# A decoder step of two mixers on eight cores: the bias of two of four mixing banks is written into PSUM by ScalarE instead of being added by a matmul of each tile

**Profiler page.** One profiled execution on the slowest core, in us unless ns is written; L12 is line 12 of the kernel. 1 busy time (PEld: TensorE's weight loads), 2 busy tenths in 40 slices (PEclk: granted clock), 3 DMA queues, 4 the chain that ended last, 5 costly groups with the idle time before them and its releaser, 6 DMA issues.

```text
span 1235.5 us, 25041 instructions; the slowest of 8 cores (1222.2 to 1235.5 us)
## 1 busy us (share of the span) xinstructions
PE 1195.9 (97%) x8880; PEld 656.5 (53%) x8880; DVE 846.0 (68%) x1474; ACT 733.9 (59%) x1404; POOL 649.0 (53%) x789
## 2 busy tenths in 40 slices
PE   4999999999899999999999999999999999999997
PEld 2656665666444445444465666666644444554443
DVE  3488887777595268636577777877769515875487
ACT  3679888888423366531368888888842435763300
POOL 5276676677512546662036677667760255567500
PEclk9999999999999999999999999999999999999999
DMA  9387877877948930399446777888685694008512
GB/s 209 52 149 146 166 150 148 171 161 131 209 143 103 166 71 2 59 152 182 119 112 140 142 160 132 169 171 184 149 177 131 115 160 79 1 1 133 107 68 77
DMA packets 103784, 157.39 MB, mean 127 GB/s; under 512 B 66544, under 2 KB 68592, under 8 KB 103664
## 3 DMA queue, kind: packets, MB, share of 16 engines
q0 software_dynamic: 27504, 95.58, 42.6%
q1 hardware_dynamic: 76160, 60.21, 21.2%
HBM read 192.73 MB, written 27.00 MB: 178 GB/s over the span
## 4 chain that ended last, share of the span: by engine, by line
PE 81%; DMA 7%; DVE 5%; ACT 2%; issue 2%; POOL 2%; SPq 0%; DVEq 0%; ACTq 0%; POOLq 0%
PE PS L305 81%; DMA ARENA<-xp 2%; DMA ARENA<-ARENA 2%; DMA XT<-ARENA 1%; DVE ARENA L1147 1%; DVE ARENA L1144 1%; DVE ARENA L1157 1%; ACT L685 1%; POOL ARENA L1478 1%; DMA WH<-wia 1%; DMA ARENA<-s 1%; DMA WBIG<-woa 1%; ACT ARENA L761 0%; DVE ARENA L1032 0%; DVE ARENA L1160 0%
## 5 line engine op out<-in xcount | busy, mean ns | idle before, releaser
L305 PE MATMUL PS<-XT,WH 128*128 128x512 bf16 x2560 | 588.9, 380 | 5.9 <-ACT ARENA L815 2.2
L305 PEld LDWEIGHTS PS<-XT,WH 128*128 128x128 bf16 x2560 | 243.1, 98 | 275.9 <-issue 12.0
L305 PE MATMUL PS<-WBIG,OT 128*128 128x512 bf16 x1024 | 228.2, 381 | 4.6 <-DMA WBIG<-woa 2.3
L305 PEld LDWEIGHTS PS<-WBIG,OT 128*128 128x128 bf16 x1024 | 99.1, 98 | 123.2 <-issue 8.6
L685 ACT ACT_TABLE_LOAD x108 | 138.6, 1283 | 2.9 <-PEq L141 1.1
L1167 DVE SCALAR_TENSOR_TENSOR ARENA<-ARENA,PS 128x512 f32<-128x512 f32 (+1 forms) x80 | 46.6, 591 | 128.8 <-ACT ARENA L816 128.8
L305 PE MATMUL PS<-WH,XT 128*128 128x128 bf16 x2048 | 129.7, 219 | 0.6 <-issue 0.6
L305 PEld LDWEIGHTS PS<-WH,XT 128*128 128x128 bf16 x2048 | 119.6, 98 | 4.8 <-issue 0.7
L1478 POOL TENSOR_TENSOR ARENA<-ARENA,GB 128x512 bf16<-128x512 f32 (+1 forms) x68 | 86.6, 1302 | 66.0 <-DVE ARENA L1194 66.0
L305 PE MATMUL PS<-WBIG,XT 128*128 128x512 bf16 x512 | 112.8, 379 | 0.0
L1429 POOL TENSOR_TENSOR ARENA<-ARENA 128x4 f32<-128x4 f32 x64 | 39.2, 613 | 134.2 <-DVE ARENA L1032 134.2
(11 more groups left out here) (163 smaller groups left out, 1897.6 us busy)
## 6 DMA issues: line engine op xcount, KB each, us to landing
WH<-wia POOLq DMA_DIRECT2D x64, 512.0 KB, 8.9
ARENA<-s SPq DMA_DIRECT2D x32, 512.0 KB, 6.2
sso<-ARENA POOLq DMA_DIRECT2D x32, 512.0 KB, 5.9
WH<-wuz POOLq DMA_DIRECT2D x32, 512.0 KB, 9.2
ARENA<-xp SPq DMA_DIRECT2D x24, 512.0 KB, 6.1
WBIG<-woa POOLq DMA_DIRECT2D x32, 256.0 KB, 5.3
WBIG<-wv POOLq DMA_DIRECT2D x16, 512.0 KB, 12.0
WBIG<-wob POOLq DMA_DIRECT2D x16, 512.0 KB, 8.5
```

What stands on the lines that cost most here:

```text
L305: return pe.matmul(out, lhsT=lhsT, rhs=rhs, start=start, stop=stop, skip_group_check=True)
```

**Old kernel.**

| | us |
|---|---|
| median of 3 runs | 1243.63 |
| lowest to highest of them | 1232.68 to 1425.09 |
| the profiled execution's own time | 1236.58 |
| its span, slowest core | 1235.5 |
| its spans over the eight cores | 1222.2 to 1235.5 |
| TensorE busy | 1195.9 (97%) |
| VectorE busy | 846.0 (68%) |
| ScalarE busy | 733.9 (59%) |
| GpSimd busy | 649.0 (53%) |
| TensorE's share of the chain that ended last | 81% |
| granted TensorE clock, the eight cores | 0.995 to 0.999 |

**Computes.**

```python
def chunk_gmlp_branch(x, w_in, lnv_g, lnv_b, w_s, b_s, w_out):
    proj = x @ w_in                                           # (B, L, 3*E_B), E_B = 2048
    u, v = jnp.split(jax.nn.gelu(proj[..., :2 * E_B]), 2, axis=-1)
    z = proj[..., 2 * E_B:]
    v = layer_norm(v, lnv_g, lnv_b)
    vc = ...reshape(bsz, n_chunks, CHUNK_B, N_GROUPS_B, GROUP_B)      # 128-chunks, 16 groups of 128
    w_causal = jnp.where(jnp.tril(ones(128, 128)), w_s, 0.0)  # (G, C, C)
    mixed = jnp.einsum('gts,bnsgc->bntgc', w_causal, vc) + b_s.T[None, None, :, :, None]
    out = u * mixed * jax.nn.silu(z)
    return out @ w_out, v
```

**Change tried.** A new function `bias_tiles` has TensorE make the bias tiles of banks 6 and 7 once a pass, ahead of the `v` stage, and VectorE copies them into the SBUF buffers BIAS, which lie in LNB. For the pass's first tile the values still lie in the banks, and the mixing matmuls accumulate on them. For tiles 1 to 7 a new function `bias_again` has ScalarE copy BIAS from SBUF into the two banks, after it has emptied them (`mix_out`), and the mixing matmuls accumulate on what it wrote. Banks 4 and 5, and the sample tile, keep their bias matmul. The load of the second layer norm's bias into LNB waits until the last of these copies. The norm of `v` is left as it was, on VectorE.

```diff
-            "aln ars axb agu ath agv amix "
+            "aln ars axb agu ath agv amix apb "
+        BIAS = [LNB[:, 0:512], LNB[:, 512:1024]]
 # TensorE
+            def bias_tiles(p):
+                for j in (2, 3):
+                    take(4 + j, "vrr", 5 + 2 * p + j)
+                    mm(bank(4 + j), LL[:, j * 128:(j + 1) * 128], RR[:, (j % 2) * 512:(j % 2 + 1) * 512], True, True).then_inc(S["prr"], 1)
+
             def mix(p, n):
...
                 for j in range(16 // gpb):
-                    take(4 + j, *(("vmo", VMO[tt, j]) if (tt, j) in VMO else ("amix", AMO[tt, j])))
+                    done = ("vmo", VMO[tt, j]) if (tt, j) in VMO else ("amix", AMO[tt, j])
+                    there = ti < 8 and j >= 2
+                    if there and n:
+                        pe.wait_ge(S["apb"], 14 * p + 2 * n + j - 3)
+                        owner[4 + j] = done
+                    else:
+                        take(4 + j, *done)
                     for g in range(j * gpb, (j + 1) * gpb):
...
-                        mm(bank(4 + j, tw, 128, (g % gpb) * tw), ng[g // 4][0:tw, (g % 4) * 128:(g % 4 + 1) * 128], wt, g % gpb == 0, False)
-                    if ti < 8:
+                        ins = mm(bank(4 + j, tw, 128, (g % gpb) * tw), ng[g // 4][0:tw, (g % 4) * 128:(g % 4 + 1) * 128], wt,
+                                 not there and g % gpb == 0, there)
+                    if ti < 8 and not there:
                         ins = mm(bank(4 + j), LL[:, j * 128:(j + 1) * 128], RR[:, (j % 2) * 512:(j % 2 + 1) * 512], False, True)
-                    else:
+                    elif ti == 8:
                         ins = mm(bank(4 + j), LLS[:, j * 128:(j + 1) * 128], RRS[:], False, True)
...
+                bias_tiles(p)
                 for n in range(NT[p]):
                     v_rows(p, n)
 # ScalarE
+            def bias_again(p, n):
+                if n == 1:
+                    a.wait_ge(S["vrr"], 8 + 2 * p)
+                for j in (2, 3):
+                    a.activation(out=bank(4 + j), in_=BIAS[j - 2], func=AF.Copy)._wait_ge(S["amix"], AMO[TB[p] + n - 1, j]).then_inc(S["apb"], 1)
...
                     if n:
                         mix_out(p, n - 1)
+                    if 1 <= n < 8:
+                        bias_again(p, n)
 # VectorE
                 v.wait_ge(S["guz"], UZN[p, 0, "end"])
+                v.wait_ge(S["vn2"], res_index(p, "a", NT[p]))
+                for j in (2, 3):
+                    v.tensor_copy(out=BIAS[j - 2], in_=bank(4 + j))._wait_ge(S["prr"], 5 + 2 * p + j).then_inc(S["vrr"], 1)
                 for n in range(NT[p]):
                     v_stats(p, n)
 # SyncE
                 load_gain(1)
+                s.wait_ge(S["apb"], 14 * (p + 1))
                 load_bias(1)
```

**Predicted.** The prediction took TensorE to bound the kernel: 6.2 us less 0.4 and some hundredths for each bank, about 5.5 us or 0.45%. From a profiled 1236.6 and median 1243.6 us it expected 1232.5 us, range 1224 to 1242.

**After the run.** The kernel needs nearly the same time, 0.48% less.

| | before | after |
|---|---|---|
| median of 20 runs, us | 1235.7 | 1230.28 |
| ratio after to before, 95% interval | | 0.9952 [0.9942, 0.9961] |
| span of the profiled execution, us | 1235.5 | 1228.4 |
| spans over the eight cores, us | 1222.2 to 1235.5 | 1219.0 to 1228.4 |
| TensorE busy, us | 1195.9 | 1189.5 |

A forecast was written before the change was run, and what follows sets the result against it.

The forecast's parts named there:

- What bounds the stage: First pass's v stage: TensorE bounds it, busy 89.43 of 90.00 us, against ScalarE's 57.48 and VectorE's 66.64 us of work.
- What a matmul is worth: Bias matmuls of banks 6 and 7: 28 net removed from TensorE at 0.22 us each, 6.2 us saved.
- The hundredths for banks with only short matmuls: Mixing in banks 6 and 7: only short matmuls follow one another, which may cost some hundredths each.
- ScalarE's copies are free: Seven tiles a pass: a 1.09 us pair behind the PSUM copies leaves the fourth gelu and the norm unmoved.
- The strongest way to the other side: v stage tiles: ScalarE's extra 1.1 us delays fourth gelu and norm, TensorE waits; 9 us more, 1246 us; no separate chance given.
- The first tile: Start of each pass's v stage: chain starts 0.4 us later behind two new matmuls, some 0.2 us lost a pass.
- VectorE's two copies: Start of the v stage: they fall into VectorE's 1.45 us of idle and the gaps between the first statistics.
- The last mixing of a pass: End of each pass's v stage: no term of its own, its removed matmuls counted at 0.22 us each like the others.

**Why the prediction was right.**

The prediction gave 5.5 us less, about 0.45%, and the measured ratio is 0.9952, 0.48% less. **The main cause is TensorE's own time in the 28 bias matmuls that are gone**, in a stage where TensorE hardly rests (busy 89.43 of 90.00 us): a tile of that stage went from 8.66 to 8.23 us. With the bias matmuls put back and everything else of the change kept, the kernel took 1.0008 of before [0.9995, 1.0021] and the tile 8.67 us.

- *What bounds the stage.* The prediction said that TensorE does. It held: each tile in the middle of the stage got shorter by what was taken out of it. Each pass has one place where TensorE waits at the start of the stage, and the first pass has another at its end; both are told below.
- *What a matmul is worth.* The prediction used 0.22 us each, 6.2 us for 28, from the distance between the starts of neighbours. The rows of 32 of them give 0.216 us, 6.0 us for 28. The 379 ns that the trace prints for one is latency and would have given 10.6 us. The Trainium skill, "TensorE: Matmul & The Clock Gate", section "Wait — 56ns, not 53.3ns?", states 215.7 ns from start to start for 512 columns; this trace agrees with 0.216 us.
- *The hundredths for banks with only short matmuls.* The prediction held back some 0.3 us, in case short matmuls in a row cost more. That was not needed: a tile got shorter by 0.43 us, which is two matmuls.
- *ScalarE's copies are free.* The prediction priced a pair at 1.09 us and placed it ahead of 1.13 us of idle before the fourth gelu. Measured: 1.12 us for the pair, 0.89 us of idle that are left, and a fourth gelu that starts 7.11 us after its `v_rows` before and after. The room was larger than the prediction counted, as ScalarE also waited 1.12 us ahead of the third gelu. Without the copies (and so without that part of the bias) the v stages took 74.74 and 74.02 us, with them 74.73 and 74.02. The strongest way to the other side, that the copies delay the norm and give 1246 us, needs more work than the change puts there: with two more copies in a tile the kernel still took 0.9957 of before [0.9944, 0.9971], and only with four more did it become slower, 1.0047 [1.0029, 1.0064].
- *Why there was room.* ScalarE has two table loads in each tile, and what follows one starts 0.02 us after its 1.28 us are over (459.89 to 461.19). The Trainium skill, "ScalarE: Activation LUTs", section "What ACT_TABLE_LOAD costs", states 1283 ns for the load, which agrees, and a drain of about 1380 ns with each switch, which this trace does not show. By an estimate with that page's figure, two such drains would make ScalarE's 7.33 us of a tile 10.1, and it, not TensorE with 8.23, would set the pace; the measurement decides.
- *The first tile: the right size for the wrong reason.* The prediction took off 0.2 us in each pass, since the chain of the first tile starts behind the two matmuls that make the bias tiles. TensorE's wait for GpSimd there did grow from 0.22 to 0.44 us, but those two delay TensorE and the chain alike and were already paid for in the 28. What is lost is the saving of one bias matmul, that of bank 6, which stood in front of the wait: the wait ends 15.56 us after the first `v_rows` began in the kernel before and 15.52 in the changed one. With the bias matmuls put back and the two new matmuls kept, the wait was 0.23 us again. VectorE's two copies took 1.29 us and fell into its idle time and the gaps between the statistics; GpSimd's first product starts 10.3 us after the first `v_rows` before and after (435.45 to 445.77, 434.59 to 444.87), so they cost nothing.
- *The step that was missed.* The last mixing of a pass was counted like the others. In the first pass it gave nothing: TensorE's next product needs a bank that VectorE empties, and its wait there grew from 0.34 to 0.77 us, just the 0.43 us that the mixing had become shorter. In the second pass the sample tile's rows of `v` come before that mixing and 32 products right after it, with no wait between, and nothing was lost. That the total came out so near is in part luck: the 0.3 us held back and not needed made up for most of the 0.4 us that was missed.

The sum with the measured terms: 28 times 0.216 is 6.0 us, less 0.2 and 0.2 for the two first tiles and 0.4 for the last mixing of the first pass, which is 5.2 us. That is what the two stages show (77.15 to 74.73 and 76.83 to 74.02), and it fits the measured 0.9942 to 0.9961, 4.8 to 7.2 us. The 0.7 us between 5.2 and the ratio's 5.9 lie within that interval and are not traced to anything. The absolute forecast of 1232.5 us was 2.2 us above the median of 1230.28: with 5.5 us off, it started from 1238.0, between the profiled execution's 1236.6 and the 1243.6 us of three runs, and over 20 runs the kernel before has 1235.7.

**What to carry to other kernels.**

Where one engine is busy without a gap, as TensorE is here, work moved off it is worth its start-to-start time, in full, as long as the engine that takes it over has idle time in the same tile, in front of the last point at which it waits anyway. Find that point (here the fourth gelu), add up the idle time of the tile ahead of it and take off what the tile gets shorter (here 1.12 and 1.13 us, less 0.43, or 1.82 us), and compare that with the added work (1.04 us for a pair in a row of copies); a little more can still be hidden by the margin further down the chain, and beyond that it comes through nearly at its full length. Then look at the first and the last tile of the stage by themselves: that is where the savings of a steady tile are lost, in front of waits whose end the change does not move.

**What the runs showed that was not expected.**

The margin was larger than ScalarE's idle time alone: with a cycle of 8.32 us on ScalarE against TensorE's 8.23, six tiles in a row cost less than 0.1 us, because GpSimd's last product of a tile ends some tenths of a microsecond ahead of the mixing that reads it. And the engine that the list of waits names need not be the one that is late: with four more copies TensorE waited 4.1 us for GpSimd (0.4 of it in the first tile, as without them) in the first pass's v stage, while ScalarE was the engine that had been given more work.
